# Projections, gates and a convolution branch issued in units between the key steps of attention

**Profiler page.** One profiled execution on the slowest core, in us unless ns is written; L12 is line 12 of the kernel. 1 busy time (PEld: TensorE's weight loads), 2 busy tenths in 40 slices (PEclk: granted clock), 3 DMA queues, 4 the chain that ended last, 5 costly groups with the idle time before them and its releaser, 6 DMA issues.

```text
span 741.7 us, 12354 instructions; the slowest of 8 cores (726.3 to 741.7 us)
## 1 busy us (share of the span) xinstructions
PE 629.9 (85%) x4222; PEld 306.7 (41%) x4222; DVE 301.0 (41%) x729; ACT 319.2 (43%) x466; POOL 119.1 (16%) x171
## 2 busy tenths in 40 slices
PE   0889899988888989899986496866999999999971
PEld 0234344445555655554442142322444444444430
DVE  1022211005636365563323454522225735735727
ACT  0011112388888889863004466540223422422413
POOL 5000000001213122130001010022221122121111
PEclk9989999999999999999999798987999999999986
DMA  8970432030000000000769960067001301311312
GB/s 97 151 128 18 75 76 48 10 57 1 3 2 2 2 2 3 1 2 0 149 148 183 221 123 1 0 111 202 1 2 59 139 30 74 125 41 70 118 58 113
DMA packets 26441, 49.02 MB, mean 66 GB/s; under 512 B 3051, under 2 KB 17292, under 8 KB 25740
## 3 DMA queue, kind: packets, MB, share of 16 engines
q0 software_dynamic: 9440, 19.93, 16.3%
q1 hardware_dynamic: 16940, 28.31, 13.3%
HBM read 50.13 MB, written 9.18 MB: 80 GB/s over the span
## 4 chain that ended last, share of the span: by engine, by line
PE 69%; DMA 10%; ACT 6%; issue 5%; SPq 5%; DVE 4%; POOL 1%; ACTq 0%; DVEq 0%; POOLq 0%
PE pd L464 12%; PE pd L643 9%; PE pd L478 8%; PE pd L1045 7%; PE pd L968 7%; PE pd L970 7%; PE pd L613 6%; DMA xT<-xt 5%; SPq L765 4%; PE pd L974 3%; PE pd L972 3%; PE pd L621 3%; PE pd L828 2%; ACT osb L414 2%; ACT pT L630 2%
## 5 line engine op out<-in xcount | busy, mean ns | idle before, releaser
L630 ACT ACTIVATE pT<-pd 128x1024 bf16<-128x1024 f32 (+3 forms) x160 | 138.0, 904 | 20.6 <-PE pd L621 13.2
L464 PE MATMUL pd<-xT,wbuf 128*128 128x512 bf16 x576 | 132.0, 392 | 11.8 <-ACT mean_sb L859 8.8
L643 PE MATMUL pd<-vaug,pT 128*128 128x130 bf16 x1088 | 89.1, 222 | 9.8 <-ACT osb L414 9.7
L464 PEld LDWEIGHTS pd<-xT,wbuf 128*128 128x128 bf16 x576 | 57.2, 100 | 86.1 <-issue 23.7
L643 PEld LDWEIGHTS pd<-vaug,pT 128*128 128x128 bf16 x1088 | 65.8, 98 | 32.0 <-issue 32.0
L968 PE MATMUL pd<-xT,wg 128*128 128x512 bf16 x256 | 61.8, 385 | 14.1 <-DVE sg L983 14.0
L978 ACT ACTIVATE sg<-pd 128x512 f32<-128x512 f32 x32 | 19.1, 597 | 119.5 <-PE pd L974 119.4
L613 PE MATMUL pd<-qT,kT 64*128 64x512 bf16 (+3 forms) x320 | 57.9, 357 | 6.5 <-ACT pT L630 5.7
L1045 PE MATMUL pd<-wout,mergedT 128*128 128x512 bf16 x256 | 59.0, 391 | 3.9 <-POOL mergedT L986 3.9
L986 POOL TENSOR_TENSOR mergedT<-sg,sg 128x512 bf16<-128x512 f32 x32 | 41.6, 1301 | 123.2 <-DVE sg L983 100.9
L970 PE MATMUL pd<-xT,wg 128*128 128x512 bf16 x256 | 60.5, 379 | 0.0
(11 more groups left out here) (106 smaller groups left out, 692.0 us busy)
## 6 DMA issues: line engine op xcount, KB each, us to landing
xres<-x SPq DMA_DIRECT2D x16, 512.0 KB, 4.1
y<-hres SPq DMA_DIRECT2D x16, 512.0 KB, 2.6
u<-upad SPq DMA_DIRECT2D x48, 135.0 KB, 4.0
wbuf<-w_blk POOLq DMA_DIRECT2D x5, 1024.0 KB, 8.2
wg<-w_gate POOLq DMA_DIRECT2D x8, 512.0 KB, 9.6
xT<-xt POOLq DMA_DIRECT2D x3, 1024.0 KB, 40.4
u<-upad SPq DMA_DIRECT2D x16, 134.8 KB, 4.7
wbuf<-w_blk POOLq DMA_DIRECT2D x8, 256.0 KB, 23.7
```

Of the source, the lines that this page charges most:

```text
L464: ins = e.matmul(ps[bank][:, :], wbuf[wi][:, c, mi * 128:(mi + 1) * 128], xT[:, c, t * 512:(t + 1) * 512], start=(c == 0), stop=(c == KC - 1))
L630: S.add("act", lambda e: e.activation(out=pT2[pi][:, :, 0:ncol], in_=pdv[:, :, 0:ncol], func=AF.Exp, scale=SCALE), writes=[("pT", 0, pi), ...
L643: ins = e.matmul(ps[bank][:, col:col + 130], pT2[pts[c]][:, c, rr * 128 - c0:(rr + 1) * 128 - c0], vaug[:, j, h, :], start=(j == 0 and fir ...
```

**Starting point.**

| | us |
|---|---|
| median of 3 runs | 743.85 |
| lowest, highest run | 742.34, 744.48 |
| the profiled execution's own time | 743.23 |
| its span on the slowest core | 741.7 |
| spans of the eight cores | 726.3 to 741.7 |
| TensorE matmul busy (PE) | 629.9 (85% of the span) |
| ScalarE busy (ACT) | 319.2 (43%) |
| VectorE busy (DVE) | 301.0 (41%) |
| GpSimd busy (POOL) | 119.1 (16%) |

**Reference program.**

```python
for the one layer l:
proj = h @ w_in[l]                                   # (B,S,5632)
q, k, v, g_attn, glu, g_conv, gates = jnp.split(proj, SPLITS, axis=-1)
# branch A: 4 heads, each with two 64-wide score maps and a 128-wide value, T5 bias, causal
o = diff_attention(q, k, v, lam, rel_bias)           # (softmax1 - lam * softmax2) @ v
o = rms_norm(o, subln_w[l]) * (1.0 - lambda_init)
o = o.reshape(B, S, ATTN_WIDTH) * jax.nn.silu(g_attn)
y_attn = o @ w_attn_proj[l]
# branch B: GLU, causal depthwise convolution of width 31, layer norm, gates
a, bgate = jnp.split(glu, 2, axis=-1)
u = a * jax.nn.sigmoid(bgate)
u = causal_depthwise_conv(u, conv_w[l], conv_b[l])
u = layer_norm(u, conv_ln_g[l], conv_ln_b[l])
u = jax.nn.silu(u) * jax.nn.silu(g_conv)
y_conv = u @ w_conv_proj[l] + b_conv_proj[l]
# merge, output projection, post norm
gate_attn, gate_conv = jnp.split(gates, 2, axis=-1)
merged = jax.nn.sigmoid(gate_attn) * y_attn + jax.nn.sigmoid(gate_conv) * y_conv
h = layer_norm(DEEPNORM_ALPHA * h + merged @ w_out[l], post_ln_g[l], post_ln_b[l])
```

**Modification.** At the start only q and k of head 0, and v of all heads, are projected. All other work between there and the final stage is cut into units: a q, k, gate or GLU projection for one head or channel group and one position tile, one convolution of 128 channels and 512 positions, a mean, a variance, or a convolution gate. Each head has a list of units, and a loop issues them one at a time between the scores of a step and the value product of an earlier step. All units accumulate in PSUM bank 3. SiLU and sigmoid are written as tanh with scaled factors. The shifted copies of the convolution's input (`u4`) are held for one channel group and position tile at a time, in two slots, where before a slot held four channel groups. The four units of the last convolution gate run after attention. The two warming matmuls per query tile are gone. Weights are laid out per head or group, and the weights `wout` and three of the eight merge-gate blocks are loaded after attention.

```diff
@@ -290,24 +293,25 @@
     NTB = T // 128
     NTT = T // 512
     NH2 = D // 512
...
-    wblk_d = dt_in("w_blk", [7, 128, KC, 512])
+    wh_d = dt_in("w_head", [4, 128, KC, 384])
+    wv_d = dt_in("w_v", [128, KC, 512])
+    wab_d = dt_in("w_ab", [4, 128, KC, 256])
+    wgc_d = dt_in("w_gc", [128, KC, 512])
     wg_d = dt_in("w_gate", [KC, 128, KC, 256])
     lam_d = dt_in("lambda_qk", [1, 256])
     subln_d = dt_in("subln_w", [1, 128])
...
+    def late_tables():
+        S.add("dve", lambda e: e.tensor_scalar(out=convw[:, :, :], in0=convw[:, :, :], scalar1=0.5, scalar2=None, op0=ALU.mult),
+              reads=["convw"], writes=["convw"])
+        S.add("dve", lambda e: e.tensor_tensor(out=w4[:, :, :, :].rearrange("p g q c -> p (g q) c"),
+                                               in0=eye32[:, :].unsqueeze(1).to_broadcast([128, 16 * NQ, 32]),
+                                               in1=convw[:, :, :].rearrange("p g q -> p (g q)").unsqueeze(2).to_broadcast([128, 16 * NQ, 32]),
+                                               op=ALU.mult),
+              reads=[("eye32", q) for q in range(4)] + ["convw"], writes=["w4"])
...
+    def mm_fm(w, c0, t, bank, keys):
+        def mm(e):
+            ins = None
+            for c in range(KC):
+                ins = e.matmul(ps[bank][:, :], w[:, c, c0:c0 + 128], xT[:, c, t * 512:(t + 1) * 512],
+                               start=(c == 0), stop=(c == KC - 1))
+            return ins
+        S.add("pe", mm, reads=keys + xT_keys(t), banks=[B(bank)])
+
+    def sink_qk(buf, key, h, t, bank, eng):
+        S.add(eng, copy_on(eng, buf[h % 2][:, t * 512:(t + 1) * 512], ps[bank][:, :]), writes=[(key, h % 2, t)], banks=[B(bank)])
+
+    def qk_unit(which, h, t, bank, eng):
+        mm_fm(wh[h % 2], 0 if which == "qT" else 128, t, bank, wh_keys(h))
+        sink_qk(qT if which == "qT" else kT, which, h, t, bank, eng)
 
...
+    def ga_unit(h, t):
+        s = len(sgac) % NSGA
+        sgac[(h, t)] = s
+        i = next_th()
+        mm_fm(wh[h % 2], 256, t, FB, wh_keys(h))
+        S.add("act", lambda e: e.activation(out=th[i][:, :], in_=ps[FB][:, :], func=AF.Tanh, scale=0.5), writes=[("th", i)], banks=[B(FB)])
+        S.add("dve", lambda e: e.scalar_tensor_tensor(out=sga[s][:, :], in0=th[i][:, :], scalar=1.0, in1=ps[FB][:, :],
+                                                      op0=ALU.add, op1=ALU.mult),
+              reads=[("th", i)], writes=[("sga", s)], banks=[B(FB)])
+
+    bth = {}
+
+    def b_unit(m, t):
+        i = next_th()
+        bth[(m, t)] = i
+        mm_fm(wab[m % 2], 0, t, FB, [("wab", m % 2)])
+        S.add("act", lambda e: e.activation(out=th[i][:, :], in_=ps[FB][:, :], func=AF.Tanh, scale=0.5), writes=[("th", i)], banks=[B(FB)])
+
+    def a_unit(m, t):
+        i = bth[(m, t)]
+        mm_fm(wab[m % 2], 128, t, FB, [("wab", m % 2)])
+        S.add("dve", lambda e: e.scalar_tensor_tensor(out=upad[:, m, 30 + t * 512:30 + (t + 1) * 512], in0=th[i][:, :], scalar=1.0,
+                                                      in1=ps[FB][:, :], op0=ALU.add, op1=ALU.mult),
+              reads=[("th", i)], writes=[("u", m, t)], banks=[B(FB)])
+
+    u4c = [0]
+    u4slot = {}
+
+    def load_u4(t, cc):
+        sl = u4c[0] % NU4
+        u4c[0] += 1
+        u4slot[(t, cc)] = sl
+        for gl in range(4):
+            for sh in range(4):
+                w = UW if sh < 3 else UW - 1
+                S.add("sp", lambda e, gl=gl, sh=sh, w=w: e.dma_start(
+                    out=u4[sl][32 * sh:32 * sh + 32, gl, 0:w],
+                    in_=upad[32 * gl:32 * gl + 32, cc, t * 512 + sh:t * 512 + sh + w]),
+                    reads=["upad0"] + [("u", cc, tt) for tt in range(max(0, t - 1), t + 1)],
+                    writes=[("u4", sl, gl, sh)], dma=True)
+
+    conv_order = [(t, cc) for t in range(NTT) for cc in range(4)]
+
+    def conv_unit(t, cc):
+        sl = u4slot[(t, cc)]
+
+        def cv(e):
+            ins = None
+            for q in range(NQ):
+                for gl in range(4):
+                    ins = e.matmul(ps[FB][32 * gl:32 * gl + 32, :], w4[:, 4 * cc + gl, q, :],
+                                   u4[sl][:, gl, 4 * q:4 * q + 512], start=(q == 0), stop=(q == NQ - 1))
+            return ins
+        S.add("pe", cv, reads=["w4", ("u4z", sl)] + [("u4", sl, gl, sh) for gl in range(4) for sh in range(4)], banks=[B(FB)])
+        S.add("dve", lambda e: e.tensor_scalar(out=ycf[:, cc, :], in0=ps[FB][:, :], scalar1=convb[:, cc:cc + 1], scalar2=None, op0=ALU.add),
+              reads=["convb"], writes=[("ycf", cc)], banks=[B(FB)], after=table_keys)
+        S.add("pool", lambda e: e.tensor_copy(ybf[:, cc, :], ycf[:, cc, :]), reads=[("ycf", cc)], writes=[("ybf", cc)], after=table_keys)
+        S.add("act", lambda e: e.activation(out=ysq[:, cc, :], in_=ycf[:, cc, :], func=AF.Square),
+              reads=[("ycf", cc)], writes=[("ysq", cc)], after=table_keys)
+        nxt = conv_order.index((t, cc)) + NU4
+        if nxt < len(conv_order):
+            load_u4(*conv_order[nxt])
...
+    def mean_unit(t):
+        def stats(e):
+            ins = None
+            for cc in range(4):
+                ins = e.matmul(ps[FB][:, :], onesdiv[:, :], ybf[:, cc, :], start=(cc == 0), stop=(cc == 3))
+            return ins
+        S.add("pe", stats, reads=[("ybf", cc) for cc in range(4)] + ["onesdiv"], banks=[B(FB)])
+        S.add("act", lambda e: e.copy(out=mean_sb[:, :], in_=ps[FB][:, :]), writes=["mean_sb"], banks=[B(FB)])
+        S.add("dve", lambda e: e.tensor_tensor(out=var_sb[:, :], in0=mean_sb[:, :], in1=mean_sb[:, :], op=ALU.mult),
+              reads=["mean_sb"], writes=["var_sb"])
+
+    def var_unit(t):
+        def stats(e):
+            ins = None
+            for cc in range(4):
+                ins = e.matmul(ps[FB][:, :], onesdiv[:, :], ysq[:, cc, :], start=(cc == 0), stop=(cc == 3))
+            return ins
+        S.add("pe", stats, reads=[("ysq", cc) for cc in range(4)] + ["onesdiv"], banks=[B(FB)])
+        S.add("dve", lambda e: e.scalar_tensor_tensor(out=var_sb[:, :], in0=ps[FB][:, :], scalar=LN_EPS, in1=var_sb[:, :],
+                                                      op0=ALU.add, op1=ALU.subtract),
+              reads=["var_sb"], writes=["var_sb"], banks=[B(FB)])
+        S.add("act", lambda e: e.activation(out=var_sb[:, :], in_=var_sb[:, :], func=AF.Ln), reads=["var_sb"], writes=["var_sb"])
+        S.add("act", lambda e: e.activation(out=rstd_c[:, :], in_=var_sb[:, :], func=AF.Exp, scale=-0.5),
+              reads=["var_sb"], writes=["rstd_c"])
+        for cc in range(4):
+            S.add("dve", lambda e, cc=cc: e.tensor_tensor(out=ycf[:, cc, :], in0=ycf[:, cc, :], in1=mean_sb[:, :], op=ALU.subtract),
+                  reads=["mean_sb"], writes=[("ycf", cc)])
+
+    def gc_unit(t, cc):
+        i = next_th()
+        u = ucT[:, cc, t * 512:(t + 1) * 512]
+        mm_fm(wv, cc * 128, t, FB, ["wgc"])
+        S.add("act", lambda e: e.activation(out=th[i][:, :], in_=ps[FB][:, :], func=AF.Tanh, scale=0.5), writes=[("th", i)], banks=[B(FB)])
+        S.add("dve", lambda e: e.scalar_tensor_tensor(out=th[i][:, :], in0=th[i][:, :], scalar=1.0, in1=ps[FB][:, :],
+                                                      op0=ALU.add, op1=ALU.mult),
+              reads=[("th", i)], writes=[("th", i)], banks=[B(FB)])
+        S.add("pool", lambda e: e.tensor_tensor(out=ycf[:, cc, :], in0=ycf[:, cc, :], in1=rstd_c[:, :], op=ALU.mult),
+              reads=["rstd_c"], writes=[("ycf", cc)])
+        j = next_th()
+        S.add("act", lambda e: e.activation(out=th[j][:, :], in_=ycf[:, cc, :], func=AF.Tanh, scale=hg[:, cc:cc + 1], bias=hb[:, cc:cc + 1]),
+              reads=[("ycf", cc), "clnf"], writes=[("th", j)])
+        S.add("dve", lambda e: e.tensor_scalar(out=ycf[:, cc, :], in0=ycf[:, cc, :], scalar1=qg[:, cc:cc + 1], scalar2=qb[:, cc:cc + 1],
+                                               op0=ALU.mult, op1=ALU.add), reads=["clnf"], writes=[("ycf", cc)])
+        S.add("dve", lambda e: e.scalar_tensor_tensor(out=ycf[:, cc, :], in0=th[j][:, :], scalar=1.0, in1=ycf[:, cc, :],
+                                                      op0=ALU.add, op1=ALU.mult),
+              reads=[("th", j)], writes=[("ycf", cc)])
+        S.add("dve", lambda e: e.tensor_tensor(out=u, in0=ycf[:, cc, :], in1=th[i][:, :], op=ALU.mult),
+              reads=[("ycf", cc), ("th", i)], writes=[("ucT", cc, t)],
+              after=[("u", cc, tt) for tt in range(max(0, t - 1), t + 1)])
+
+
...
+    def do(f, *a):
+        return lambda: f(*a)
+
+    torder = (3, 0, 2, 1)
     LOOK = 2
-    ptc = [0, 0]
+
+    def qk_units(h):
+        out = []
+        for t in range(NTT):
+            out.append(do(qk_unit, "kT", h, t, FB, "dve"))
+            out.append(do(qk_unit, "qT", h, t, FB, "act"))
+        return out
+
+    def ba_units(m):
+        out = []
+        for t in range(NTT):
+            out.append(do(b_unit, m, t))
```

(170 more changed lines are left out.)

469 lines of the change are left out of this document (141 added, 328 removed).

**Estimate beforehand.** The prediction took TensorE to bound the kernel nearly everywhere. From 742 us, savings of 38, about 18, some 10 and perhaps 15 us left about 660; returning waits of about 40 us gave 700 us, range 670 to 736.

**Outcome.** New time over old: 1.2145, so slower.

The change made the kernel slower. It takes 902.4 us where the kernel before takes 743.1 us: 1.2145 times as long, with a 95% interval of 1.2116 to 1.2173. Executions in which the cores of one die ran at a lower clock than the other's (969.4 us here) are left out of this and of every later comparison. The forecast was 700 us, within 670 to 736.

The account below looks back on a forecast made before the run.

Parts of the forecast that it names:

- TensorE's work stays and its neighbours can cover its waits: Between start and final stage: TensorE's work is unchanged, and nearly all of it gets neighbours to cover its waits; about 660 us.
- The waits that come back: At the moved units: waits for the one PSUM bank and for the shifted copies add together about 40 us.
- The bank was priced by the operations that read it: At every unit's one PSUM bank: gate read-outs cost some 10 us, and as much again where VectorE has an epilogue.
- The shifted copies were priced at 20 us: At the convolution units: 256 smaller transfers, 9.4 us of issue per convolution with only two slots, stall 20 us.
- The start was counted among the gains: At the kernel's start: with warming matmuls and stage seams, it was to save perhaps 15 us.
- Reduced clock was to give back 10 us: In the convolution stage, where TensorE's clock falls to 0.87 and 0.78: some 10 us of reduced clock goes.
- The way in which it could end slower: Waits hold TensorE's in-order queue at 84 projections and 16 convolutions, 130 us in all, about 790 us; chance of slower 0.08.
- The dissolved convolution stage was credited with 38 us of idle time: In the convolution stage: TensorE works only 72.4 of 110 us, and the 38 us of idle time goes.
- the expected gain: Over the whole kernel: removed idle time, reduced clock, warming matmuls and seams leave about 660 of 742 us before new waits.

**Why the prediction was wrong.**

The main cause of the slowdown is that the moved units hold up the matrix engine's queue. TensorE executes in order, so a unit whose PSUM bank or input is not ready stops attention's own products too: at one unit of head 3 it stood 6.52 us, with value products behind it that were ready. Ahead of the final stage its idle time rose from 78 to 203 us, and its clock was low behind the long gaps, so about the same matmuls took 44 us longer (447.8 instead of 404.3 us). The largest single part is that all units share one PSUM bank: with a second bank the kernel took 832.2 us instead of 902.4. The shifted copies of the convolution's input are next (845.5 us with only the first two of sixteen convolutions' copies loaded), then the tables built in front of the first head (875 us with them built at the start). With these three removed it took 748.6 us, so they make up 154 of the 159 us by which it is slower.

Point by point:

- **TensorE's work stays and its neighbours can cover its waits: right, where a unit finds its bank and its input ready.** With a second unit bank, copies for the first two convolutions only, and the tables built at the start, TensorE was busy 82.3 of 86.7 us in head 0 and 84.3 of 89.0 in head 1, units included, at a clock of 0.98. Its busy time ahead of the final stage was 404.6 us, about that of the kernel before.

- **The waits that come back were put at 40 us: this is the step that failed.** The prediction gave 20 us to the shared bank and the attention epilogue on VectorE, and 20 us to the shifted copies. Removed one at a time, they were worth 70 us (832.2 with a second bank) and 57 us (845.5 with two loads), 127 us for the two. The mechanisms were named rightly; the sizes were off by three to one.

- **The bank was priced by the operations that read it: 0.6 us on ScalarE and 0.7 us on VectorE, against about 1 us of cover.** These durations held: the attention gates' tanh took 597 ns and their product 687 ns (medians). But VectorE executes in order as well, and whatever it was doing or waiting for came first. The longest such wait after the start lies behind head 3. VectorE's timeline in the kernel after (start, us, engine, line, operation; in brackets the idle time before it and what ended it):

```profile
626.78 0.17 DVE L895 TENSOR_SCALAR rstd<-ssq 128x4 f32<-128x4 f32 x1
628.24 5.10 DVE L904 SCALAR_TENSOR_TENSOR oab<-od,rstd,subw 128x128 bf16<-128x128 f32 x4 [1.29 <-POOL rstd L898]
633.27 0.68 DVE L701 SCALAR_TENSOR_TENSOR th<-th,pd 128x512 f32<-128x512 f32 x1
```

  and TensorE's:

```profile
620.27 2.29 PE L518 MATMUL pd<-xT,wv 128*128 128x512 bf16 x8 [0.29 <-DVE oaT L917]
634.09 3.57 PE L518 MATMUL pd<-xT,wv 128*128 128x512 bf16 x8 [11.53 <-DVE th L701]
```

  The unit's matmuls (L518) ended at 622.6 us. VectorE ran a whole attention epilogue, waited for GpSimd's reciprocal root, ran four slow products (L904), and reached the 0.68 us read-out (L701) at 633.3 us. The bank was held for more than 11 us, not for 1.3. The rest of the convolution gate does the same to the next unit: behind the read-out its product with the reciprocal deviation, a second tanh and three further operations pass through GpSimd, ScalarE and VectorE in turn. With this chain left out, on top of the three causes, the kernel took 718.4 us instead of 748.6. ScalarE's queue, which the prediction did not price, is held too: with the three causes removed, TensorE still waited 16.3 us in the two later heads for exponentials, 6.8 us of it at once, while ScalarE stood at the variance unit's logarithm, which waited for VectorE.

- **The shifted copies were priced at 20 us from 9.4 us of issue per convolution.** The issue did cost nearly that: 527 ns each, 8.4 us for 16, for a quarter of the bytes that took 587 ns before. TensorE waited 35.5 us for them, at 8 of the 16 convolutions. The rest of the 57 us went with the waits; 14 of it are busy time that heads 2 and 3 no longer needed, with less time at the low clock. What makes up the other 7 us is not separated.

- **The start was counted among the gains; it was a loss of 27 us.** The prediction did not ask what else VectorE does between the projections and the first units. It waited 12.35 us for a bias table that goes through memory, and then built the convolution's weight table in 4.43 us, while TensorE stood 17.32 us. Before, the bias tables lay beside 64 projection units, of which 24 were left, and the weight table was built at 336 us, behind attention, where nothing waited for it.

- **Reduced clock was to give back 10 us; instead busy time rose by 44.** The prediction saw the low clock only in the stage that it removed, and did not count that new gaps bring it along. In the kernel after, units behind gaps of 6.5 and 11.5 us took 3.57 us instead of 1.89. The Trainium skill, "TensorE: Matmul & The Clock Gate", section "Part 1: The HAM clock gate (the "warmup" mystery)", says that the gate passes either half or all of the pulses; these unit times agree with it.

- **The way in which it could end slower was the right one, and priced too low.** It was that these very waits hold TensorE's queue at nearly every unit, 130 us in all and a time of 790 us. It left out the clock and the tables, and the waits were fewer and longer than it had them: in the five largest groups TensorE waited 47 times for a read-out in front of a projection unit, 91.6 us in all, and 8 times for a convolution's copies, 35.5 us. Slower was given a chance of 0.08.

- **The dissolved convolution stage was credited with 38 us of idle time; only 23.5 us were its own.** The stretch from 400 to 510 us, from which the 38 us were read, takes in the start of the final stage at 482.6 us. Of the kernel before, first these two stretches (length, then TensorE's busy time), then a line of TensorE and one of VectorE:

```profile
400.00:482.60 82.60, 59.10 (x510) 24.99 (x509) 40.34 (x61) 47.50 (x68) 2.12 (x4) 0.88 0.50 100
482.60:510.00 27.40, 13.27 (x56) 5.46 (x55) 7.50 (x12) 7.14 (x11) 7.82 (x12) 0.75 0.79 178
507.40 3.24 PE L968 MATMUL pd<-xT,wg 128*128 128x512 bf16 x8 [13.97 <-DVE sg L983]
505.19 0.69 DVE L937 TENSOR_SCALAR lng<-lng 128x1024 f32<-128x1024 f32 x1 [16.45 <-DMA lnb<-post_ln_b]
```

  The other 14 us (27.4 - 13.3) are one wait of 13.97 us: VectorE waited for the post norm's weights to land before it scaled them, and the read-outs of the merge gates stood behind. The kernel after no longer has that scaling, and its final stage is 10 us shorter (249.4 instead of 259.4 us). So this gain seems to come from a line that the edit dropped, not from the units; no run separates the two.

- **Part of the expected gain is there once the waits go.** With a second unit bank, early tables, and 14 of 16 loads of copies, the softmax row sums and the gate's chain left out, it took 718.4 us, 24 below the kernel before. What a complete kernel with two unit banks and early tables would take was not tried. Of the 58 us between that run and the 660 us that the prediction expected without new waits, some 41 us are idle time left in heads 2 and 3 (15.9 + 25.3 us); the rest is not separated.

**What to carry to other kernels.**

Work that is put between the steps of another loop must be priced by the longest time for which it can hold an in-order queue, not by its own length: count, for its bank and its input, everything that stands ahead of the read-out on the other engines' queues. Give such units at least two accumulators before anything else (here worth 70 of 159 us), and let no read-out stand behind an operation that waits for a third engine or a transfer. On TensorE, count long gaps twice, once as idle time and once as slower matmuls behind them: here units behind gaps of 6.5 and 11.5 us ran at half speed, though not every unit behind a short gap did.

**What the runs showed of the hardware.**

VectorE's products of two SBUF operands were held up by GpSimd. The usual duration of the product at L904 (attention's epilogue in the kernel after) is 346 ns, but beside GpSimd's multiplication of two tiles four took 5.10 us, from 628.24 us on. GpSimd's timeline shows it running just then:

```profile
628.13 5.06 POOL L704 TENSOR_TENSOR ycf<-ycf,rstd_c 128x512 f32<-128x512 f32 x4
```

The same line's durations (least, median, most) are first those of the kernel after, then those of the run with the gate's chain, and with it this GpSimd operation, left out.

```profile
L904 DVE SCALAR_TENSOR_TENSOR oab<-od,rstd,subw x64: 338/346/1353, 152.5 to 632.0; 128x128 bf16<-128x128 f32 x64
```

```profile
L907 DVE SCALAR_TENSOR_TENSOR oab<-od,rstd,subw x64: 343/346/353, 121.0 to 458.7; 128x128 bf16<-128x128 f32 x64
```

The Trainium skill, "SBUF — State Buffer", section "SBUF: two separate sides", says that VectorE and GpSimd hold a shared pair of ports one at a time, each for a whole instruction, and counts a VectorE operation with two SBUF inputs among those that need it beside a GpSimd operation that reads SBUF. This trace agrees: a product of 0.35 us lasts up to 1.35 us, about one GpSimd operation of 5.06 / 4 = 1.27 us. GpSimd's own operations were not held up in turn: the same multiplication has a median of 1265 ns over its 16 uses.

SyncE's time to issue a shifted copy hardly depended on its size: 587 ns for 135 KB, 527 ns for 33.8 KB (medians). Cutting 64 transfers into 256 therefore multiplied its issue time by about 3.6 (64 x 587 ns = 37.6 us, 256 x 527 ns = 134.9 us).
